# Residual additions, gate differences and GLA norm weights made by GpSimd in a hybrid decoder layer

**Profile.** One profiled execution on the slowest core, in us unless ns is written; L12 is line 12 of the kernel. 1 busy time (PEld: TensorE's weight loads), 2 busy tenths in 40 slices (PEclk: granted clock), 3 DMA queues, 4 the chain that ended last, 5 costly groups with the idle time before them and its releaser, 6 DMA issues.

```text
span 3918.5 us, 65030 instructions; the slowest of 8 cores (3899.6 to 3918.5 us)
## 1 busy us (share of the span) xinstructions
PE 3606.1 (92%) x18893; PEld 1572.1 (40%) x19254; DVE 2028.8 (52%) x4197; ACT 1908.8 (49%) x3858; POOL 26.2 (1%) x51
## 2 busy tenths in 40 slices
PE   6759899989999999999999999999999999998978
PEld 2324344433444444433344444343344444443333
DVE  2345364464656555464465656465365647456342
ACT  2345446455544536545453545645544554645531
POOL 1000000000000000000000000000000000000000
PEclk8869999999999999999999999999999999999989
DMA  9979843422434342342435343342344434342233
GB/s 230 216 166 170 184 162 105 175 98 108 162 140 170 130 175 98 130 151 108 151 119 203 110 152 139 121 169 78 119 162 153 160 140 162 116 165 97 87 132 137
DMA packets 97263, 562.99 MB, mean 144 GB/s; under 512 B 11823, under 2 KB 13183, under 8 KB 45220
## 3 DMA queue, kind: packets, MB, share of 16 engines
q1 hardware_dynamic: 87316, 529.63, 38.8%
q0 software_dynamic: 9616, 29.18, 5.4%
HBM read 544.96 MB, written 61.87 MB: 155 GB/s over the span
## 4 chain that ended last, share of the span: by engine, by line
PE 75%; DVE 10%; issue 6%; DMA 4%; ACT 4%; DVEq 0%; ACTq 0%; SPq 0%
PE ps L880 29%; PE ps L916 21%; PE ps L1041 7%; PE ps L1020 4%; PE ps L887 3%; PE ps L1029 2%; DVE s_rp L1409 2%; PE ps L906 1%; PE ps L867 1%; DVE s_x L1415 1%; DMA s_x<-w_ada 1%; DMA s_wslot<-wb 1%; DVE s_t L1428 1%; PE ps L840 1%; DMA s_wslot<-wb_in 1%
## 5 line engine op out<-in xcount | busy, mean ns | idle before, releaser
L880 PE MATMUL ps<-s_hT,s_wslot 128*128 128x512 bf16 x5473 | 1287.7, 383 | 46.6 <-DMA s_wslot<-wb 15.8
L1232 ACT ACTIVATE s_Pt<-ps,s_nbias 128x512 bf16<-128x512 f32 (+3 forms) x1280 | 728.7, 621 | 666.9 <-PE ps L1029 357.7
L916 PE MATMUL ps<-s_wslot,s_arena 128*128 128x512 bf16 x4017 | 924.5, 379 | 20.6 <-DMA s_wslot<-wb 16.4
L880 PEld LDWEIGHTS ps<-s_hT,s_wslot 128*128 128x128 bf16 x5632 | 539.8, 99 | 664.8 <-issue 77.2
L916 PEld LDWEIGHTS ps<-s_wslot,s_arena 128*128 128x128 bf16 x4096 | 398.0, 98 | 476.0 <-issue 18.5
L1526 DVE TENSOR_TENSOR s_arena<-s_arena 128x512 bf16<-128x512 bf16 x512 | 217.8, 425 | 636.2 <-ACT s_arena L1247 628.6
L1247 ACT ACTIVATE s_arena<-ps 128x512 bf16<-128x512 f32 x448 | 266.5, 595 | 399.8 <-PE ps L880 399.4
L1041 PE MATMUL ps<-s_Pt,s_Vint 128*128 128x512 bf16 (+3 forms) x1217 | 335.6, 352 | 30.9 <-issue 10.5
L887 PE MATMUL ps<-s_wslot,s_hT 128*128 128x512 bf16 x1507 | 342.2, 382 | 23.1 <-DMA s_wslot<-wb_in 11.5
L1499 DVE TENSOR_TENSOR s_Pt<-s_Pt,s_Mown 128x256 bf16<-128x256 bf16 (+1 forms) x512 | 126.7, 255 | 290.9 <-ACT s_Pt L1232 277.2
L1020 PE MATMUL ps<-s_Qt,s_Kt 64*128 64x512 bf16 (+3 forms) x1280 | 245.0, 356 | 29.1 <-ACT s_Pt L1232 24.2
(11 more groups left out here) (175 smaller groups left out, 3006.8 us busy)
## 6 DMA issues: line engine op xcount, KB each, us to landing
s_wslot<-wb SPq DMA_DIRECT2D x256, 1024.0 KB, 4.9
s_wslot<-wb_in SPq DMA_DIRECT2D x93, 1024.0 KB, 5.5
s_R<-x SPq DMA_DIRECT2D x128, 512.0 KB, 8.5
s_wslot<-wb_out SPq DMA_DIRECT2D x32, 1024.0 KB, 8.7
out<-s_x SPq DMA_DIRECT2D x60, 512.0 KB, 6.3
wb<-w_ff POOLq DMA_DIRECT2D x16, 1024.0 KB, 36.7
s_arena<-w_ada SPq DMA_DIRECT2D x4, 2048.0 KB, 21.2
s_x<-w_ada SPq DMA_DIRECT2D x8, 1024.0 KB, 12.4
```

The lines of the kernel that those rows point to most:

```text
L880: mm = e.matmul(ps[k][:, :], lhsT=wv(sl)[:, kc, c0:c0 + 128], rhs=hT[w][:, kc, :], start=(kc == 0), stop=(kc == 7))
L916: mm = e.matmul(ps[k][:, :], lhsT=uT[:, fc, tt * 128:(tt + 1) * 128], rhs=wv(sl)[:, fl, :], start=(fc == 0), stop=(fc == 31), skip_group_c ...
L1232: e.activation(out=Pt[:, (2 * st + par) % NPT, lo:TB], in_=ps[k][:, lo:TB], func=AF.Exp, bias=nbias[:, h:h + 1], scale=1.0).then_inc(free[ ...
```

**Old kernel.**

| | before |
|---|---|
| time, median of 3 runs | 3921.98 us (3918.1 to 4012.21) |
| the profiled execution's own time | 3920.25 us |
| its span on the slowest core | 3918.5 us |
| TensorE (PE) busy | 3606.1 us, 92% |
| VectorE (DVE) busy | 2028.8 us, 52% |
| ScalarE (ACT) busy | 1908.8 us, 49% |
| GpSimd (POOL) busy | 26.2 us, 1% |
| granted TensorE clock, mean by core | 0.969 to 0.972 |

**Computes.**

```python
def gla_mixer(q, k, v, log_a):              # chunked, per head
    b = jnp.cumsum(g, axis=3)
    b_last = b[:, :, :, -1:, :]
    b_ref = b[:, :, :, C // 2 - 1:C // 2, :]
    att = jnp.einsum('bhnid,bhnjd->bhnij', q * jnp.exp(b - b_ref), k * jnp.exp(b_ref - b))
    ...
    kv = jnp.einsum('bhncd,bhncv->bhndv', k * jnp.exp(b_last - b), v)
    decay = jnp.exp(b_last[:, :, :, 0, :])
    ...

    h = modulate(rmsnorm(x, g_mix[l]), shift_a, scale_a)
    proj = h @ w_in[l]
    gq, gk, gv, gr, gg, mq, mk, mv = jnp.split(proj, IN_SPLITS, axis=-1)
    log_a = jax.nn.log_sigmoid((gg @ w_gla_gate[l] + b_gla_gate[l]).astype(jnp.float32)) / GLA_TAU
    o_gla = gla_mixer(...)
    o_gla = rmsnorm(o_gla.astype(x.dtype), g_gla_out[l].reshape(GLA_HEADS, GLA_DV))
    o_gla = o_gla.reshape(B, S, GLA_V_W) * jax.nn.silu(gr)
    o_moba = moba_mixer(mq, mk, mv, rel_bias).reshape(B, S, MOBA_W)
    y = jnp.concatenate([o_gla, o_moba], axis=-1) @ w_out[l]
    x = x + gate_a[:, None, :] * y
    h = modulate(rmsnorm(x, g_mlp[l]), shift_m, scale_m)
    x = x + gate_m[:, None, :] * (jnp.square(jax.nn.relu(h @ w_ff1[l])) @ w_ff2[l])
return rmsnorm(x, g_final)
```

**Patch.** From block 1 on GpSimd makes the eight residual additions of a block (two buffers `rp` now) and the two gate-sum differences of the next block. VectorE keeps the products that read PSUM. ScalarE's five gate-factor activations (`gz3`) move from behind the fourth `op` group to behind the first `gr` group. The GLA norm's weights are no longer multiplied into gr: gr is multiplied by its sigmoid straight from PSUM, in one product that frees the bank, and GpSimd multiplies the transposed rows `attnT` by the weights, one value for each partition and head.

```diff
@@ class Plan, front: output projection, then gr and gv
                     if ch == 0 and tt == 0 and here:
                         self.gz(n)
-                    if ch == 0 and tt in (1, 3) and here:
-                        add(("gz2" if tt == 1 else "gz3", n))
+                    if ch == 0 and tt == 1 and here:
+                        add(("gz2", n))
...
                 if i == 0 and T >= 2:
                     self.take(("mt", n), "A")
                     add(("mt", n))
-                if i < 2 and not prev:
-                    add(("gz2" if i == 0 else "gz3", n))
+                if i == 0 and not prev:
+                    add(("gz2", n))
+                if i == (0 if prev else 1):
+                    add(("gz3", n))
@@ buffers
-    rp = sb("rp", (128, 512), F32)
+    rp = [sb("rp%d" % i, (128, 512), F32) for i in range(2)]
-    gout_bc = sb("gout_bc", (128, 512), F32)
+    goutT = sb("goutT", (128, 4), F32)
@@ new helpers
+        def pool_adds(g):
+            return g >= 1
+
+        def scale_gla(e, c):
+            csl = slice(c % NT * 128, (c % NT + 1) * 128)
+            freed(e, ("btr", c))
+            e.wait_ge(bcast_in, 48)
+            e.tensor_tensor(out=attnT[:, 0:4, csl], in0=attnT[:, 0:4, csl], in1=A(goutT, 0, [[4, 128], [1, 4], [0, 128]]), op=ALU.mult).then_inc(go_s, 1)
+
+        def add_residual(e, g, i):
+            ch, tt = i // 4, i % 4
+            freed(e, ("op", g, i))
+            if ch == 0:
+                e.wait_ge(x_in[tt], x_res_count(g))
+                if g and g < nb - 1:
+                    e.wait_ge(x_out[tt], 16 * g)
+            e.tensor_tensor(out=xsum(g)[:, tt, ch * 512:(ch + 1) * 512], in0=R[:, tt, ch * 512:(ch + 1) * 512], in1=rp[i % 2][:], op=ALU.add).then_inc(x1_done, 1)
+
+        def gate_differences(e, g):
+            e.wait_ge(cum_s, 4 * g + 2)
+            for o, last in ((gsp, 63), (eC, 127)):
+                e.tensor_tensor(out=o.rearrange("p (c t) -> p c t", t=128), in0=cum.rearrange("p (c t) -> p c t", t=128),
+                                in1=A(arena, 3072 + last, [[8192, 128], [128, 8], [0, 128]]), op=ALU.subtract).then_inc(cum_s, 1)
@@ GpSimd
+            for it in plan.items:
+                kind = it[0]
+                if kind == "op" and pool_adds(it[1]):
+                    add_residual(e, it[1], it[2])
+                elif kind == "gz2" and pool_adds(it[1] - 1):
+                    gate_differences(e, it[1])
+                elif kind == "gla" and it[2] == 7 and it[1] > 0:
+                    scale_gla(e, it[3])
@@ TensorE, output projection
                     if i == 0:
-                        for t_ in range(NT):
-                            freed(e, ("btr", 4 * g + t_))
+                        e.wait_ge(go_s, 4 * g + 4)
                         e.wait_ge(mo_s, 4 * g + 4)
@@ ScalarE, gr
                     if n > 1:
-                        e.wait_ge(t3_s, n - 1)
+                        freed(e, ("gr", (n - 2) // 4, (n - 2) % 4))
@@ VectorE
-                    if i:
-                        e.wait_ge(x1_done, n)
+                    if i > 1:
+                        e.wait_ge(x1_done, n - 1)
                     elif g:
                         e.wait_ge(x2_done, 8 * g)
-                    e.tensor_tensor(out=rp[:], in0=ps[k][:, :], in1=gate_a[:, ch * 512:(ch + 1) * 512], op=ALU.mult).then_inc(free[k], 1)
-                    freed(e, ("op", g, i))
-                    ...
-                    e.tensor_tensor(out=xsum(g)[:, tt, ch * 512:(ch + 1) * 512], in0=R[:, tt, ch * 512:(ch + 1) * 512], in1=rp[:], op=ALU.add).then_inc(x1_done, 1)
-                elif kind == "gr":
-                    ...
-                    e.wait_ge(sig_s, 3 * n + 1)
-                    e.wait_ge(bcast_in, 48)
-                    e.tensor_tensor(out=t3[:, tt, :], in0=ps[k][:, :], in1=gout_bc[:], op=ALU.mult).then_inc(free[k], 1)
+                    e.tensor_tensor(out=rp[i % 2][:], in0=ps[k][:, :], in1=gate_a[:, ch * 512:(ch + 1) * 512], op=ALU.mult).then_inc(free[k], 1)
+                    if not pool_adds(g):
+                        add_residual(e, g, i)
                 elif kind == "gr2":
                     _, g, tt = it
                     n = 4 * g + tt
+                    k = at["gr", g, tt][0]
                     e.wait_ge(sig_s, 3 * n + 3)
-                    freed(e, ("gr", g, tt))
-                    e.tensor_tensor(out=t3[:, tt, :], in0=t3[:, tt, :], in1=sig[n % 2][:], op=ALU.mult).then_inc(t3_s, 1)
+                    e.tensor_tensor(out=t3[:, tt, :], in0=ps[k][:, :], in1=sig[n % 2][:], op=ALU.mult).then_inc(free[k], 1)
...
-                    e.wait_ge(cum_s, 4 * g + 2)
-                    for o, last in ((gsp, 63), (eC, 127)):
-                        e.tensor_tensor(... op=ALU.subtract).then_inc(cum_s, 1)
+                    if not pool_adds(g - 1):
+                        gate_differences(e, g)
...
+                    elif step == 7 and g == 0:
+                        scale_gla(e, c)
```

More of the change, by code:

```diff
@@ L442, in build_nc @@
     b_gg_d = din("b_gla_gate", (1, 256))
-    g_out_d = din("g_gla_out", (1, 512))
+    g_out_d = din("g_gla_out", (128, 4))
     relb_d = din("rel_bias", (32, 8))
@@ L548, in build_nc @@
     c4 = t3[0:4, :, :].rearrange("p t d -> p (t d)").bitcast(F32)
-    g8 = rp[0:8, 0:256].rearrange("p (q n) -> p q n", n=128)
+    g8 = rp[0][0:8, 0:256].rearrange("p (q n) -> p q n", n=128)
     c4e = gate_a[:, 0:32]
@@ L621, in build_nc @@
         sig_s = sem("sig_step")
-        t3_s = sem("t3_made")
         lg_s = sem("gate_softplus_made")
@@ L642, in build_nc @@
         f2_pe = sem("ff2_slot_read")
+        go_s = sem("gla_rows_scaled")
         block = es.enter_context(nc.Block())
@@ L711, in _ @@
                     if h == 3:
-                        e.dma_start(out=gout_bc[:], in_=A(g_out_d, 0, [[0, 128], [1, 512]])).then_inc(bcast_in, 16)
+                        e.dma_start(out=goutT[:], in_=g_out_d.ap()[:, :]).then_inc(bcast_in, 16)
                         e.dma_start(out=gfin_bc[:], in_=A(g_fin_d, 0, [[0, 128], [1, D]])).then_inc(bcast_in, 16)
@@ L1404, in _ @@
                         freed(e, ("gate", g // nblk, 3))
-                    if i:
-                        e.wait_ge(x1_done, n)
+                    if i > 1:
+                        e.wait_ge(x1_done, n - 1)
                     elif g:
                         e.wait_ge(x2_done, 8 * g)
-                    e.tensor_tensor(out=rp[:], in0=ps[k][:, :], in1=gate_a[:, ch * 512:(ch + 1) * 512], op=ALU.mult).then_inc(free[k], 1)
-                    freed(e, ("op", g, i))
[L1411 to L1414, removed]
-                    e.tensor_tensor(out=xsum(g)[:, tt, ch * 512:(ch + 1) * 512], in0=R[:, tt, ch * 512:(ch + 1) * 512], in1=rp[:], op=ALU.add).then_inc(x1_done, 1)
-                elif kind == "gr":
-                    _, g, tt, _s = it
-                    n = 4 * g + tt
-                    k = at["gr", g, tt][0]
-                    e.wait_ge(sig_s, 3 * n + 1)
-                    e.wait_ge(bcast_in, 48)
-                    e.tensor_tensor(out=t3[:, tt, :], in0=ps[k][:, :], in1=gout_bc[:], op=ALU.mult).then_inc(free[k], 1)
+                    e.tensor_tensor(out=rp[i % 2][:], in0=ps[k][:, :], in1=gate_a[:, ch * 512:(ch + 1) * 512], op=ALU.mult).then_inc(free[k], 1)
+                    if not pool_adds(g):
+                        add_residual(e, g, i)
                 elif kind == "gr2":
@@ L1442, in _ @@
                                              op0=ALU.mult, op1=ALU.add).then_inc(cum_s, 1)
-                    e.wait_ge(cum_s, 4 * g + 2)
-                    for o, last in ((gsp, 63), (eC, 127)):
-                        e.tensor_tensor(out=o.rearrange("p (c t) -> p c t", t=128), in0=cum.rearrange("p (c t) -> p c t", t=128),
-                                        in1=A(arena, 3072 + last, [[8192, 128], [128, 8], [0, 128]]), op=ALU.subtract).then_inc(cum_s, 1)
+                    if not pool_adds(g - 1):
+                        gate_differences(e, g)
                 elif kind == "qk":
@@ L1530, in _ @@
                     k = ready(e, ("f2", g, ch, tt))
+                    rp_ = rp[n % 2][:]
                     if ch + tt:
@@ L1535, in _ @@
                         e.wait_ge(x1_done, 8 * g + 8)
-                    e.tensor_tensor(out=rp[:], in0=ps[k][:, :], in1=gate_m[:, ch * 512:(ch + 1) * 512], op=ALU.mult).then_inc(free[k], 1)
+                    e.tensor_tensor(out=rp_, in0=ps[k][:, :], in1=gate_m[:, ch * 512:(ch + 1) * 512], op=ALU.mult).then_inc(free[k], 1)
                     freed(e, ("f2", g, ch, tt))
-                    e.tensor_tensor(out=xsum(g)[:, tt, ch * 512:(ch + 1) * 512], in0=xsum(g)[:, tt, ch * 512:(ch + 1) * 512], in1=rp[:], op=ALU.add).then_inc(x2_done, 1)
+                    e.tensor_tensor(out=xsum(g)[:, tt, ch * 512:(ch + 1) * 512], in0=xsum(g)[:, tt, ch * 512:(ch + 1) * 512], in1=rp_, op=ALU.add).then_inc(x2_done, 1)
     return nc
@@ L1562, in make_inputs_common @@
```

(2 more changed lines are left out.)

**Effect.** About level: a run takes 0.23% more time than it did.

The changed kernel takes 3928.02 us (median), the kernel before 3922.45 us in the same series of runs. The ratio is 1.0023 with a 95% interval of 1.0012 to 1.0033: slower, by about 9 us. The medians are over all 19 runs of each kernel, and the ratio leaves out the runs, up to 4459 us, in which the four cores of a die (half of the chip), or all eight, show a lower clock. The prediction had the direction, but forecast about 23 us.

What follows compares the result with a forecast made beforehand. TensorE, busy 92% of the span, was taken as the bound. VectorE's relief against the longer ScalarE chain and GpSimd's slower additions came to 1.5 us a front, times 15 is +22 us on 3922: 3945 us, range 3895 to 4000.

Steps and rivals of the forecast that it cites:

- the direction: Whole kernel: predicted slower, 3945 us against 3922.
- The gate factors: Five ScalarE activations, moved between the last residual addition and the front's end, lengthen that chain by 4.0 us a front.
- the last residual addition: On GpSimd, against 1975.74: 4.3 us earlier at VectorE's speed, 2.2 earlier at 1.5 times its durations, 1.1 later at twice.
- the gr product: At the front's end, needing only one product for gr gives back 0.5 us of the chain a front.
- ScalarE's chain: From last residual addition through four gr chains to transposes: TensorE waits for it; grows 4.0 us, gives back 0.5 us.
- The rival of the forecast: In the front, GpSimd nearly matches VectorE and bank waits shrink 3 us a front: 3877 us; no chance of its own given.
- the bank waits: In the front, TensorE waits for banks VectorE holds: 27.0 + 17.3 + 15.8 us, about 4 us a front.

**Why the forecast had the direction and missed the size.**

The main cause of the measured outcome: the five gate-factor activations on ScalarE were moved into the one stretch in which ScalarE holds the front. This costs some 65 us, more than the 56 us that everything else in the change gives. Put back, with all the rest of the change in place, the kernel took 3854.6 us, a ratio of 0.985; with them moved it is 1.0023. The parts, each as the difference of two measured ratios times 3920 us:

| part | ratios | us |
|---|---|---|
| gr gated in one product, norm weights on GpSimd | 1 to 0.9932 | -27 |
| second buffer for the gated product | 0.9932 to 0.9907 | -10 |
| gate factors moved behind the first gr chain | 0.9907 to 1.0072 | +65 |
| additions and differences on GpSimd | 1.0072 to 1.0023 | -19 |
| all | | +9 |

Each ratio is uncertain by 0.001 to 0.002, so each part by some 5 to 10 us. The traces agree: from the first output projection to the last the mean of the eight cores is 3448.9 us before, 3423.1 with the first part, 3412.9 with the second, 3475.8 with the third and 3458.6 with all four, which makes the parts -26, -10, +63 and -17 us. The one product and the place of the norm's weights were not separated.

**The gate factors were forecast at 4.0 us a front, +60 us in all, and that held.** In the kernel before they ran in a gap: in a front without block selection ScalarE had waited 6.38 us before them and waited 0.96 us behind them. Moved alone in the kernel before they cost 1.37%, 54 us. With the gr part and two buffers in place they cost 65 us: 3.5 to 4.0 us in each of the 14 fronts in which they were moved, 53 us in all, and the rest mostly in the stretches behind the fronts.

**That the last residual addition, on GpSimd, would come earlier than before in fronts with block selection and at about the same time without it, held too.** The forecast had it 2.2 us earlier at 1.5 times VectorE's durations and 1.1 us later at twice, and some 2.5 us earlier still with block selection. GpSimd took 1.27 us for an addition (1.84 times VectorE's 0.69) and 1.90 for a difference (1.56 times), within this range. The last addition ended 0.74 us earlier without block selection and 3.6 to 4.0 us earlier with it. The way there was another in two points. The forecast let GpSimd start when the scans end, and the scans, 3.35 us long beside a GpSimd addition instead of 2.33, ended 1.0 us late. And without block selection GpSimd gave nothing: with the additions put back on VectorE and the two buffers kept, the last one ends after 19.44 us in most of these fronts, against 19.45 on GpSimd and 20.19 before. There the gain is that of the second buffer, by which VectorE's next product no longer waits for the addition before it. That the total came near the forecast is in part luck. With additions and differences put back on VectorE the changed kernel took 3944.2 us, a ratio of 1.0072. Together the second buffer and GpSimd's arithmetic gave 29 us; the forecast, midway between 1.5 and 2 times, has about 0.5 us a front for them and 2.5 more in the eight with block selection, some 28 us.

The Trainium skill, GPSIMD Engine Reference, section "Elementwise — side-by-side cycle accounting", gives a ratio of 1.96 to VectorE for a longer fp32 addition; the trace has 1.84 for this one.

**The step that failed is the gr product, put at 0.5 us a front, 8 us in all; it gives 27 us.** This is the part in which gr is gated in one product instead of two. The forecast took ScalarE's chain as what ends the gr stretch, and counted only what stands behind its last activation. That tail, from ScalarE's last activation to the second transposes, did shrink about as forecast, by 0.40 us (1.55 to 1.15). What it put at nothing is that ScalarE itself waited for VectorE in the kernel before. VectorE there made three instructions of 0.68 us for each gr/gv pair, began them only when four row scalings were done, and worked without a pause until its last product, 1.33 us past ScalarE's last activation (1987.83 against 1986.50). ScalarE waited 0.82 us for one of these products to free its buffer. With one product less for each group, measured with both buffers, this wait fell to 0.23 us, and from the last addition to the end of the fourth gr chain (ScalarE's three activations for one gr group) it took 10.17 us instead of 10.76. So most fronts without block selection became 1.0 us shorter with a single buffer, and those with it 0.2 to 1.2 us. In all that is 12 us; the other 14 us of the gain lie behind the fronts. With 27 us in place of 8 the forecast's sum comes to about +3 us, and with 65 us in place of 60 for the gate factors to about +8, beside the measured +9.

**TensorE's clock was not in the sum.** A front of the kernel before that ended in waits of 1.40 and 1.91 us was followed by half the clock (0.50 granted) from the second transposes on; with the gr product and the second buffer alone the waits were about 0.9 and 1.0 us and the clock stayed at full in that front. The stretch to the next output projection took 197.5 us instead of 199.1. In the changed kernel one wait of 4.75 us stands before the transposes there, and each group of 16 takes 1.87 us at half clock instead of 1.05. Over all cores the second transposes were slowed in 58 of 112 fronts of the kernel before, in all 112 of the changed one, and in 2 with the gate factors put back. The Trainium skill, TensorE: Matmul & The Clock Gate, section "What's actually happening", describes the clock as lowered by default and released by activity; the trace agrees in the two levels and in the falls behind idle time. How much of the 27 us is clock was not isolated by a run of its own. An estimate comes from the mean granted clock between the first and the last output projection, 0.990 before and 0.993 with the gr part and one buffer: what is missing to full clock is 35 us of that stretch before and 24 us after, so clock accounts for about 11 us at most by this estimate.

**The rival of the forecast, that GpSimd keeps up and the bank waits shrink by 3 us a front, is not what happened.** Some waits that VectorE caused did go: those before the output matmuls, 15.8 us, are absent from the changed kernel. But TensorE then only reached the transposes earlier and waited there for ScalarE, 62.1 us in 14 waits.

**What to carry to other kernels.**

When work leaves an engine, find the chain that ends the stage and ask of each part of the change whether it lengthens or shortens that chain; here a move of 4 us of activations from a gap into the chain ate a gain of 1.5%. Where two engines alternate over the same buffers, compare their time for one round (here 1.80 us for VectorE and 1.95 for ScalarE) and when each can start, before calling one of them the limit: a wait of either on the other's buffer shows that it is not alone. A slower engine is worth using where it takes the tail off a busy one (here only in the fronts with block selection), and a second buffer between producer and consumer is a gain of its own.

**What the runs showed of the hardware that was not expected.**

VectorE and GpSimd lengthen each other's instructions. Timeline of the changed kernel, core 4, at two places:

```profile
1694.06 3.76 POOL L702 TENSOR_TENSOR s_arena<-s_arena 128x1024 f32<-128x1024 f32 x2 [2.81 <-DVE s_arena L1464]
...
1696.15 1.75 DVE L1430 TENSOR_SCALAR s_mrow<-s_selt 128x128 bf16<-128x128 f32 x1
...
1952.39 3.35 DVE L1464 TENSOR_TENSOR_SCAN s_arena<-s_scan,s_arena 128x512 f32<-128x512 bf16 x2
1952.74 1.92 POOL L697 TENSOR_TENSOR s_x<-s_R,s_rp 128x512 f32<-128x512 f32 x1 [1.02 <-DVE s_rp L1443]
```

The small conversion of the mask rows takes 1.75 us instead of 0.23, and ends 0.08 us after GpSimd's second difference (1697.90 against 1697.82). The two scans take 3.35 us instead of 2.33, and the addition that meets them 1.92 instead of 1.27. The Trainium skill, SBUF — State Buffer, section "SBUF: two separate sides", describes a pair of SBUF ports that the two engines share as an exclusive lock, which an operation of GpSimd or certain ones of VectorE, among them those with two SBUF inputs, hold for the whole instruction. The trace agrees, since the second engine's instruction grows by about the rest of the first's.

The rest of core 4 agrees. The 8 conversions of mask rows that overlap an instruction of GpSimd take 1.74 us, the other 24 take 0.23. The 31 squares of the MLP (128x512 bf16) that overlap one take 0.91 us in the mean, the other 481 take 0.42. VectorE's products of PSUM and the gate do not grow: the 83 that overlap one take 0.68 us, the other 45 take 0.69. In all, the conversions grew from 7.3 to 19.4 us, the comparisons that make their input from 7.2 to 19.3, the scans from 37.3 to 43.5 and the squares from 217.8 to 232.5 us.

In the second of the two places, a front without block selection, this delay reaches the last residual addition: GpSimd waited 1.22 us for the scans, which ended 1.0 us late, and then worked without a pause until that addition ended at 1967.02. How much of it reaches the transposes was not isolated.
